# Hybrid decoder layer on eight cores: merged sample matmuls, angle tables read for 64 partitions, later small loads, first weights in 256 KB blocks, and four PLE units moved between and behind the last gate units

## What was changed

The second keys and the four new ones of a sample lie side by side, so its scores are one matmul a head group in place of two; its masking is done by a select on the 4 columns that differ, and by masks on the transposed probabilities. Two transposes in place of four and two value matmuls in place of four follow; ScalarE copies the result in two parts in place of one. The sums of the squared queries move from behind unit h0 to the head of the score step, their roots behind b0 and their reciprocals to b1, and ScalarE evaluates one dummy exponential right behind the roots. The angle tables are read for 64 partitions and copied to the other 64 by ScalarE. The first four weight blocks come in halves of 256 KB, each with its own semaphore. The cached keys, the cached values, p and both parts of the PLE weights are loaded later. PLE units 0 to 3 stay where they were, with the convolution's norm sum behind unit 3; units 4, 5, 6 and 7 stand behind gate units 5, 6 and 7 (6 and 7 both behind the last). GpSimd does the last addition of tile 6.

```diff
-ZQ, ZS = T, T + NQ // NKV * OWN
+ZQ, ZS = T + WIN, T + WIN + NQ // NKV * OWN
...
+EMB = KT // 2
...
-    units += ple
+    units += ple[:EMB]
     for kind in ("oc", "oa"):
         units += [(kind, n, None, [(c + n // 2, (n % 2) * CT + k, k) for k in range(CT)]) for n in range(KT)]
...
     c += FT
     gate = [whole("gt", n, c + n) for n in range(KT)]
     units += [("gt", n, 0, tiles[:-1]) for _, n, _, tiles in gate[:EARLY]]
-    units += [("gt", n, None, tiles[-1:] if n < EARLY else tiles) for _, n, _, tiles in gate]
+    gate = [("gt", n, None, tiles[-1:] if n < EARLY else tiles) for _, n, _, tiles in gate]
+    units += gate[:EMB + 1]
+    for n in range(EMB + 1, KT):
+        units += [gate[n], ple[n - 1]]
+    units.append(ple[KT - 1])
...
+HALVED = 4
...
-PE_AT = {"norm0": ("q", 0, 0), "sums_k": ("q", 2), "vt": ("q", 3), "sums_q": ("h", 0), "scores": ("h", 1),
-         "pt": ("h", 3), "pv": ("p", 1), "normc": ("p", 7), "norma": ("oc", 3),
+PE_AT = {"norm0": ("q", 0, 0), "sums_k": ("q", 2), "vt": ("q", 3), "scores": ("h", 1),
+         "pt": ("h", 3), "pv": ("p", 1), "normc": ("p", 3), "norma": ("oc", 3),
          "norm1": ("up", 2), "norm2": ("gt", 1, 0)}
 
-SIDE_AT = {"norm0": ("k", 0), "norm_k": ("q", 3), "vt": ("c", 0), "gain_q": ("h", 0), "rope_k": ("c", 0), "norm_q": ("c", 1),
+SIDE_AT = {"norm0": ("k", 0), "norm_k": ("q", 3), "vt": ("c", 0), "gain_q": ("h", 0), "rope_k": ("c", 0), "angles": ("q", 3), "norm_q": ("h", 1), "inv_q": ("b", 1),
...
+        turned = p_t[:, :, :, :].rearrange("p g s c -> p (g s c)")
...
-        none_prev, nsink, ck, cv, state = columns(attn_in, 1, 2 * QT, WIN, P, 2 * CT)
+        none_prev, old_t, new_t, nsink, state = columns(attn_in, 1, 16, 16, 2 * QT, 2 * CT)
...
-        smask, nsink_s = columns(smp_in, WIN + SMP, NKV)
+        is_new, nsink_s = columns(smp_in, SMP, NKV)
...
+            elif c < HALVED:
+                if t % (KT // 2) == 0:
+                    eng.wait_ge(half_landed[c, 2 * t // KT], 16)
...
-            small = {1: [(const_in[:, :], "const", const_landed)],
+            small = {1: [(const_in[0:HD, :], "const", const_landed)],
                      3: [(attn_in[:, :], "attn", attn_landed), (smp_in[:, :], "smp", attn_landed)],
-                     5: [(w_p[:, 0:1024], "w_p", wp_landed[0])],
-                     6: [(p[:, :], "p_t", p_landed), (w_p[:, 1024:2048], "w_p_rest", wp_landed[1])]}
+                     4: [(roped[:, T:T + WIN], "ck", ck_landed)],
+                     7: [(w_p[:, 0:1024], "w_p", wp_landed[0])],
+                     8: [(p[:, :], "p_t", p_landed), (cv[:, :], "cv", cv_landed)],
+                     40: [(w_p[:, 1024:2048], "w_p_rest", wp_landed[1])]}
...
                 if pair < ALONE // 2:
                     for c in (2 * pair, 2 * pair + 1):
-                        sp.dma_start(chunk(c), ins["w_alone"][c]).then_inc(alone_landed[c], 16)
+                        if c < HALVED:
+                            for half in range(2):
+                                sp.dma_start(chunk(c)[:, half * CHUNK // 2:(half + 1) * CHUNK // 2], ins["w_half"][2 * c + half])\
+                                    .then_inc(half_landed[c, half], 16)
+                        else:
+                            sp.dma_start(chunk(c), ins["w_alone"][c - HALVED]).then_inc(alone_landed[c], 16)
...
-                sp.wait_ge(y_made, n + 1)
+                if n == KT - 2:
+                    sp.wait_ge(y_made_pool, 1)
+                else:
+                    sp.wait_ge(y_made, n + 1 if n < KT - 2 else n)
...
             def decoded_scores(g):
+                pe.wait_ge(ck_landed, 16)
                 rows = slice(g * HD, (g + 1) * HD)
                 c0 = g * (WIN + SMP)
-                pe.matmul(banks[0:16, B3, c0:c0 + WIN], roped[rows, z_s], ck[rows, :], start=True, stop=True)
-                pe.matmul(banks[0:16, B3, c0 + WIN:c0 + WIN + SMP], roped[rows, z_s], roped[rows, 2 * P:T],
+                pe.matmul(banks[0:16, B3, c0:c0 + WIN + SMP], roped[rows, z_s], roped[rows, 2 * P:T + WIN],
                           start=True, stop=True).then_inc(s_score_full, 1)
...
-                if name == "sums_q":
+                if name == "scores":
+
+                    pe.wait_ge(rope_done, 3)
+                    pe.wait_ge(root0_made, 1)
                     pe.wait_ge(q_squared, 1)
                     for m in range(QT):
-                        pe.matmul(banks[:, B6, NKV * m:NKV * (m + 1)], z_sq[:, ZQ + m * OWN:ZQ + (m + 1) * OWN], heads[:, 0:P:HD],
+                        pe.matmul(banks[:, B3, NKV * m:NKV * (m + 1)], z_sq[:, ZQ + m * OWN:ZQ + (m + 1) * OWN], heads[:, 0:P:HD],
                                   start=True, stop=True)
-                    pe.matmul(banks[0:16, B6, 2 * QT:2 * QT + NKV], z_sq[:, z_s], heads[:, 0:P:HD], start=True, stop=True)\
+                    pe.matmul(banks[0:16, B3, 2 * QT:2 * QT + NKV], z_sq[:, z_s], heads[:, 0:P:HD], start=True, stop=True)\
                         .then_inc(sums_q_full, 1)
-                if name == "scores":
-                    pe.wait_ge(attn_landed, 16 * 2)
-
-                    pe.wait_ge(rope_done, 3)
-                    pe.wait_ge(root0_made, 1)
-                    decoded_scores(0)
-
-                    pe.wait_ge(q_rooted, 1)
+
                     pe.wait_ge(k_rooted, 1)
                     pe.wait_ge(v_t_made, 1)
 
                     for i in range(QT // 2):
+                        if i:
+                            pe.wait_ge(q_rooted, 1)
+                            decoded_scores(0)
                         for e_ in range(2):
                             for g in range(NKV):
                                 rows = slice(g * HD, (g + 1) * HD)
...
                     for g in range(NKV):
-                        pe.transpose(banks[:, B3, g * 16:(g + 1) * 16], s_s[:, g, 0:WIN], ident[0:16, 0:16])
-                        e = pe.transpose(banks[0:SMP, B3, 32 + g * 16:32 + (g + 1) * 16], s_s[:, g, WIN:WIN + SMP],
-                                         ident[0:16, 0:16])
+                        e = pe.transpose(banks[:, B3, g * 16:(g + 1) * 16], s_s[:, g, :], ident[0:16, 0:16])
                     e.then_inc(s_p_t_full, 1)
...
-                    for g in range(NKV):
-                        rows = slice(g * HD, (g + 1) * HD)
-                        pe.matmul(banks[rows, B3, 0:16], cv[:, rows], p_ts[:, g, :], start=True, stop=False)
-                        e = pe.matmul(banks[rows, B3, 0:16], v_ts[:, rows], p_tn[:, g, :], start=False, stop=True)
-                    e.then_inc(s_pv_full, 1)
+                    pe.wait_ge(cv_landed, 16)
+                    pe.matmul(banks[:, B3, 0:NKV * 16], cv[:, :], p_ts[:, :, :], start=True, stop=False)
+                    pe.matmul(banks[:, B3, 0:NKV * 16], v_ts[:, :], p_tn[:, :, :], start=False, stop=True).then_inc(s_pv_full, 1)
...
+                if name == "angles":
+                    act.wait_ge(const_landed, 16)
+                    act.activation(const_in[HD:P, :], const_in[0:HD, :], ACT.Copy).then_inc(angles_made, 1)
...
-                                   banks[:, B6, 0:2 * QT].rearrange("p (i e g) -> p i g e", i=2, g=NKV), ACT.Sqrt, bias=eps[:, 1:2])
-                    act.activation(stat_s[:, rq, :], banks[0:16, B6, 2 * QT:2 * QT + NKV], ACT.Sqrt, bias=eps[0:16, 1:2])\
+                                   banks[:, B3, 0:2 * QT].rearrange("p (i e g) -> p i g e", i=2, g=NKV), ACT.Sqrt, bias=eps[:, 1:2])
+                    act.activation(stat_s[:, rq, :], banks[0:16, B3, 2 * QT:2 * QT + NKV], ACT.Sqrt, bias=eps[0:16, 1:2])\
                         .then_inc(q_rooted, 1)
+                    act.activation(root[:, 0:1], eps[:, 0:1], ACT.Exp)
                 if name == "mask_s":
...
-                    act.activation(o[:, :, OWN:NM], banks[:, B3, 0:16].rearrange("p (m t) -> p m t", m=QT), ACT.Copy)\
-                        .then_inc(o_made, 1)
-                    act.wait_ge(o_made, 1)
+                    for g in range(NKV):
+                        rows = slice(g * HD, (g + 1) * HD)
+                        act.activation(o[rows, :, OWN:NM], banks[rows, B3, g * 16:(g + 1) * 16].rearrange("p (m t) -> p m t", m=QT),
+                                       ACT.Copy).then_inc(o_made, 1)
+                    act.wait_ge(o_made, 2)
...
+                if kind == "p" and n == KT - 2:
+                    wait_taken(pool, "p", n)
+                    pool.tensor_tensor(x2[:, n, :], sigm[:, n % 2, :], x2[:, n, :], ALU.add).then_inc(y_made_pool, 1)
...
-                if name == "norm_q":
+                if name == "inv_q":
...
-                    dve.wait_ge(sums_q_full, 1)
-                    dve.stream_shuffle(z_sq[:, ZQ:Z], z[:, ZQ:Z], PARTNER).then_inc(partnered, 1)
+                    dve.stream_shuffle(turned[:, ZQ:Z], z[:, ZQ:Z], PARTNER).then_inc(partnered, 1)
...
-                    dve.tensor_tensor(s_s[:, :, :], banks[0:16, B3, 0:2 * (WIN + SMP)].rearrange("p (g k) -> p g k", g=NKV),
```

(99 more changed lines are left out.)

## What the kernel has to compute

```python
h = rmsnorm(x, g_mix_norm)
q, k, v, b_gate, c_gate, hc = split(h @ w_in)         # 512, 128, 128, 512, 512, 512 columns
q, k = rope(rmsnorm(q, g_q)), rope(rmsnorm(k, g_k))   # 8 query heads, 2 key heads of 64
o_attn = sink_attention(q, k, v, window mask, sinks)  # prompt: window of 128; sample: cache of 128 keys and 4 new ones
o_conv = b_gate * conv3(c_gate * hc)
x = x + concat(rmsnorm(o_attn), rmsnorm(o_conv)) @ w_o
x = x + square(relu(rmsnorm(x, g_mlp_norm) @ w_up)) @ w_down      # 1024 -> 4096 -> 1024
x = x + sigmoid(rmsnorm(x, g_ple_norm) @ w_ple_gate) * (p @ w_ple)
```

## Where the time went without the edit

| what | value |
|---|---|
| time, median of 3 | 207.56 us (207.29 to 207.78) |
| profiled execution's own time | 207.17 us |
| its span on the slowest core (8 cores: 204.3 to 205.4) | 205.4 us |
| TensorE busy in the span | 199.8 us (97%) |
| VectorE, ScalarE, GpSimd busy | 78.4, 34.4, 29.0 us |
| TensorE's share of the chain that ended last | 89% |
| a DMA of the first weights in that chain | 6% |
| read from HBM, mean rate over the span | 54.20 MB, 269 GB/s |
| granted TensorE clock | 1.000, 0.998 at the lowest core |

### Its profile

The page is one execution under the profiler, slowest core; times in us unless marked ns, Lnnn a source line. Parts: engine busy times, 40 slices in busy tenths (PEclk is TensorE's granted clock), DMA queues, the critical chain, the costliest instruction groups (busy, mean ns, idle before and its releaser), DMA issues.

```text
span 205.4 us, 4097 instructions; the slowest of 8 cores (204.3 to 205.4 us)
## 1 busy us (share of the span) xinstructions
PE 199.8 (97%) x1697; PEld 195.3 (95%) x1697; DVE 78.4 (38%) x256; ACT 34.4 (17%) x94; POOL 29.0 (14%) x76
## 2 busy tenths in 40 slices
PE   7989999999999999999999999999999999999993
PEld 7868998999799999999999999999999999999993
DVE  1535774999465733322333332410110011011553
ACT  4311203983610410000000000000000000000421
POOL 3000152113434740000000000000110111011000
PEclk9999999999999999999999999999999999999999
DMA  6999999999999999999999999999999950000011
GB/s 158 259 276 344 326 336 340 320 357 333 337 332 327 341 340 345 325 351 327 354 340 346 341 337 332 332 349 324 319 345 337 337 211 3 0 0 3 13 54 40
DMA packets 11202, 55.41 MB, mean 270 GB/s; under 512 B 1280, under 2 KB 2832, under 8 KB 5680
## 3 DMA queue, kind: packets, MB, share of 16 engines
q1 hardware_dynamic: 11184, 55.15, 80.7%
HBM read 54.20 MB, written 1.08 MB: 269 GB/s over the span
## 4 chain that ended last, share of the span: by engine, by line
PE 89%; DMA 6%; SPq 2%; DVE 0%; issue 0%; ACT 0%
PE banks L515 85%; DMA weights<-in_w_alone 6%; SPq L337 1%; PE banks L415 1%; PE banks L442 1%; SPq L348 1%; PE banks L428 0%; PE banks L395 0%; PE banks L374 0%; PE banks L391 0%; PE banks L448 0%; SPq L335 0%; ACT sigm L618 0%; DVE sigm L915 0%; DVE t_scaled L906 0%
## 5 line engine op out<-in xcount | busy, mean ns | idle before, releaser
L515 PE MATMUL banks<-x1g,weights 128*128 128x132 f32 x512 | 58.0, 276 | 0.0
L515 PEld LDWEIGHTS banks<-x1g,weights 128*128 128x128 f32 x512 | 57.8, 190 | 0.0
L515 PE MATMUL banks<-sq,weights 128*128 128x132 f32 x512 | 57.8, 276 | 0.0
L515 PEld LDWEIGHTS banks<-sq,weights 128*128 128x128 f32 x512 | 57.7, 190 | 0.0
L515 PE MATMUL banks<-h,weights 128*128 128x132 f32 (+1 forms) x256 | 30.8, 279 | 1.2 <-DMA weights<-in_w_alone 1.2
L515 PEld LDWEIGHTS banks<-h,weights 128*128 128x128 f32 x256 | 29.8, 190 | 2.0 <-DMA weights<-in_w_alone 1.8
L896 DVE TENSOR_SCALAR relu<-banks 128x132 f32<-128x132 f32 x32 | 9.4, 295 | 37.7 <-PE banks L515 37.7
L612 ACT ACTIVATE x2g<-x,x_rows 128x132 f32<-128x132 f32 x8 | 3.2, 405 | 112.0 <-DVE x L902 112.0
L900 DVE TENSOR_TENSOR t_scaled<-banks,rvar 128x132 f32<-128x132 f32 x8 | 2.4, 295 | 51.4 <-PE banks L515 51.4
L515 PE MATMUL banks<-x2g,weights 128*128 128x132 f32 x128 | 14.7, 276 | 0.0
L515 PEld LDWEIGHTS banks<-x2g,weights 128*128 128x128 f32 x128 | 14.6, 190 | 0.0
(11 more groups left out here) (160 smaller groups left out, 150.5 us busy)
## 6 DMA issues: line engine op xcount, KB each, us to landing
weights<-in_w SPq DMA_DIRECT2D x43, 1024.0 KB, 19.0
weights<-in_w_alone SPq DMA_DIRECT2D x10, 512.0 KB, 14.7
x_rows<-in_x_rest SPq DMA_DIRECT2D x7, 258.0 KB, 6.3
out_y_t<-x SPq DMA_DIRECT2D x8, 66.0 KB, 1.6
w_p<-in_w_p SPq DMA_DIRECT2D x1, 512.0 KB, 19.5
w_p<-in_w_p_rest SPq DMA_DIRECT2D x1, 512.0 KB, 18.4
x_rows<-in_x_first SPq DMA_DIRECT2D x1, 282.0 KB, 3.3
out_u_t<-u SPq DMA_DIRECT2D x1, 272.0 KB, 7.6
```

The source lines that it names most:

```text
L515: e = pe.matmul(bank, w, operand(kind, k), start=(i == 0 and first), stop=(last and part is None))
```

## On the chip

The kernel needs nearly the same time, 0.28% more.

The changed kernel took 208.2 us in the median of 13 runs, against 207.55 us for the kernel before in 13 runs; the ratio is 1.0028, 95% interval 1.0019 to 1.0037. It is slower by 0.65 us, where 0.86 us less were forecast. Two later calls, on two chips, gave ratios of 0.9992 (0.9964 to 1.0020) and 0.9994 (0.9963 to 1.0026) for the same kernel, so the loss of 0.3% is not found everywhere; the forecast gain is found nowhere. The ratios, and the medians further down, leave out executions in which the cores of a die ran at a lower clock; of the 13 runs above one is such, and without it the median is 208.17 us.

A forecast was written before the change was run, and what follows sets the result against it. TensorE's instruction stream was taken to bound the kernel, ending with its last matmul plus a serial tail. Start, merging, tail and new wait: 207.56 - 0.4 - 0.45 - 0.6 + 0.6 = 206.7 us, range 205.8 to 207.7.

The forecast's parts named there:

- The tail gives back 0.6 us: Last gate matmul to last store's issue: two PLE units of about 0.45 us each hide scaling and sigmoid, giving back 0.6 us.
- The merging of the sample's small matmuls saves 0.45 us: Sample's attention matmuls: two value matmuls take about half of four's 0.8 us; with fewer transposes and score matmuls, 0.45 us.
- Smaller first weight blocks save 0.4 us at the start: Kernel start: TensorE begins on the first 256 KB, taking 0.4 us off 1.2 us of waiting for weights.
- The missing slack ahead of the output projection costs 0.6 us: Fourth output projection unit: TensorE arrives at 57.6 us, the norm chain ends at about 58.1; a new 0.6 us wait charged.
- The strongest way to slower: Convolution's norm chain over 2 us late, 2 KB rows slow first blocks: 1.8 us more, 208.5 us; chance of slower 0.10.

## Afterwards

### Why the prediction was wrong

The kernel was forecast to gain 0.86 us and lost 0.65. The main cause of the outcome is the completion of the last store. Two PLE units (each multiplies the layer's per-position input p by a block of w_ple) were moved behind the last gate unit, and that hid the scaling and the sigmoid, as was forecast: from TensorE's last matmul to the start of the last store 0.83 us are left of 1.36. But it also made tile 6 ready within 0.3 us of tile 7, so that their two stores start 0.4 us apart and not 1.8 us. The span then ended 2.96 us behind the start of the last store on the mean core, where it had been 2.01 us. With PLE unit 6 put ahead of the last gate unit and nothing else changed, the 2.0 us were back on all cores, and in one call on one chip the time fell from 207.30 to 206.64 us; with one store for both tiles the end came 2.1 to 2.3 us behind its start. The intervals of the single ratios overlap; it is the ends behind the last store that part the theories: 2.0 to 2.1 us on all cores with the stores parted, over 2.2 us on 22 of 24 cores with them close, in three profiles of the changed kernel. The bytes had moved within 1.3 us of the last start in both kernels; what grew is the wait behind them.

Step by step:

- **The tail gives back 0.6 us**, since two of the four serial operations ahead of the last store are hidden. This is the step that failed. The serial operations shrank by 0.53 us, right in size, but the sum stopped at the start of the last store and took its duration as fixed. That duration grew by 0.96 us, so the tail lost 0.43 us: a miss of 1.0 us out of the 1.5 us between the forecast and the measured change. The price of a PLE unit was taken as 0.45 us from six of them in 2.97 us, which is 0.50; four of them measured 1.80 us, so the 0.45 was right and its working was not.
- **The merging of the sample's small matmuls saves 0.45 us.** Mis-sized. Counted from the end of the products ahead of them, the two merged value products took 0.67 us where the four took 0.71, so almost nothing came off; the forecast had read 0.8 us for the four, by their starts. The transposes gained 0.03 us. Parting the score products around the sample's cost 0.19 us (2.12 us in two groups against 1.93 in one), and the sample's own scores gave back only 0.02 us a head group (0.33 us against 0.35). From the first norm's matmul to the transposes of the probabilities the mean core gained 0.1 us; core 0, which waits for nothing there in either kernel, gained 0.05 us (31.91 to 31.86). Half the number of small matmuls was taken for half the time.
- **Smaller first weight blocks save 0.4 us at the start.** In the first profile nothing came off: the first norm's matmul came at 14.62 us on the mean core, before it was 14.61. The wait for the first weights, 1.2 us, was read on the slowest core alone. Three of the eight cores waited for weights (0.7 to 1.2 us); the five others waited for the rows of x instead, ahead of the first weight block (core 0 for 1.2 us), and no smaller weight block helps there. After the change no core waited for the first four blocks, but all eight waited for the rows (0.2 to 1.5 us), and two of them 0.5 and 0.2 us for a later block. The size stays open, for the point moves between executions of the same kernel: 14.62, 14.03 and 14.45 us in three profiles of the changed one. Over all nine profiles of kernels with the new start the mean is 14.30 us, and with the old start there are two, 14.61 and 14.51 us, so about 0.3 us may have come off.
- **The missing slack ahead of the output projection costs 0.6 us**, since four PLE units no longer stand there to cover the norm's chain. Right in mechanism, and 0.42 us in size: the distance between the two norm matmuls grew from 3.82 to 4.24 us, and with the PLE units back in front it was 3.83. The first of the three rotating banks is freed only behind ScalarE's table load, a root, VectorE's reciprocal and a scaling. VectorE's scalings of the attention output, which the forecast did not name, end with the root (56.91 and 56.89 us) and hold the reciprocal as long.
- **The strongest way to slower**, a late convolution norm and slow first blocks, did not come: TensorE reached the convolution norm's matmul 1.9 us earlier, the 1.8 us of the four PLE units and little else, without waiting for its sums, and all of the change without the move of the PLE units had a ratio of 0.9982.

By the mean spans, the sum is 0.0 for the start, -0.1 for the attention stretch, +0.42 for the wait, -0.53 for the shorter tail and +0.96 for the longer store: +0.75 us, next to 0.65 us between the medians.

What stays open is the size of the last term, which differs from profile to profile: for the same kernel the mean end behind the last start was 2.96, 2.49 and 3.08 us, and the ratio to the kernel before 1.0028, 0.9992 and 0.9994. The two later ratios would put the time at 207.4 us, near the upper end of what was forecast as possible, but with almost none of the forecast gain. For the kernel before with its last two stores held together it was only 2.24 us. So in these runs a long end comes only with a small distance between the stores, but the distance does not fix its size, and what in the memory or the queues makes the difference was not isolated.

### What to carry to other kernels

A store that ends the kernel is not done when it is issued: read the time from its issue to the end of the span, and keep the store before it well ahead of it (or make both one), since time won on the engines can be lost again there. When a stage's wait is read from the slowest core, look at the others first; here it was another wait on five of eight. Compare a point of the stream over several executions before a few tenths of a us are put down to a change. And halving the number of small matmuls does not halve their time: take the price of one of the merged shape, from the end of what runs ahead of it.

### What the runs showed of the hardware

In the changed kernel two stores of 66 KB started back to back, 0.4 us apart, completed later than one of 132 KB. From the start of the last one to the end of the span it took 2.0 to 2.1 us on every core where the stores were 1.8 us or more apart, 2.1 to 2.3 us for the single store of 132 KB, and 2.1 to 3.7 us for the pair; in the kernel before with its last two stores held together, 2.1 to 2.6 us. Stores 0.5 us apart were as short as 2.0 us on four cores and took 2.6 to 2.9 us on the other four.

In the Trainium skill, "DMA: Bandwidth & Descriptors", the section on the anatomy of one DMA, written for DMAs that GpSimd issues, says that most of the fixed cost is the receipt of the write by the target memory, without which the semaphore can't be updated, and that this can take surprisingly long for HBM. The stores here are issued by SyncE. For a lone one the trace shows a smaller share: all its bytes had moved within 1.3 us of its start, and it landed at 1.6 us. For the pair it agrees: on core 6 the bytes had moved within 1.3 us too, and the store landed at 3.3 us. That a second store close ahead can lengthen this part, to an end 3 us behind the start on the mean core in two of three profiles, is what the runs here add.

A value product of 128x32 (weights 128 wide) cost nearly as much as two of 128x16 (weights 64 wide): 0.67 us for two merged matmuls against 0.71 us for four, counted from the end of the matmuls ahead.
